# Prompt attention by pairs of heads: one value matmul for two heads, in two parts

## What was changed

Two heads (j and j + 1) of a query tile are now one unit, so there are 16. Each unit has two parts, each of which becomes ready by itself: selected keys, and then window and compressed keys. A piece is one block of 128 keys for two heads and both g (four transposes), and the value product of a block and g streams both heads: 256 columns for one loading of the values. The gated output is written for two heads at once. GpSimd scales the two heads and both g of a branch before a transpose of that branch starts. The score ring grows to 8400 columns and is placed by branch, in the place that came free longest ago; the order of query tiles changes, and each round turns four pieces where it turned four or five. The gather of early chunks stays in the middle of the stage (unit 8 of 16).

```diff
-AT_RING, AT_LEAD, AT_GROUP, AT_SLOTS = 6912, 4, 4, 5
-AT_ORDER = (0, 4, 7, 1, 6, 2, 5, 3)
+AT_RING, AT_LEAD, AT_GROUP, AT_SLOTS = 8400, 4, 4, 5
+AT_ORDER = (0, 7, 1, 6, 2, 5, 3, 4)
 AT_SHORT_FIRST = (4, 5, 6)
+AT_PARTS = ((1,), (2, 0))
...
+        self.N = 2 * NT
+        self.steps, self.last_step = [], {}
+        for w in range(self.N):
+            i = self.tile(w)
+            for part, branches in enumerate(AT_PARTS):
+                full, rest = [], []
+                for q in range(2):
+                    for br in branches:
+                        width = self.width(w, br)
+                        cuts = list(range(0, width, 512))
+                        short_first = i in AT_SHORT_FIRST and len(cuts) == 2
+                        for lo in cuts:
+                            n = min(512, width - lo)
+                            first, final = (n < 512, n == 512) if short_first else (lo == 0, lo + 512 >= width)
+                            (full if n == 512 else rest).append((w, q, br, lo, n, first, final))
+                packed = []
+                for piece in rest:
+                    for s in packed:
+                        if sum(p[4] for p in s) + piece[4] <= 512:
+                            s.append(piece)
+                            break
+                    else:
+                        packed.append([piece])
+                self.steps += packed + [[p] for p in full] if i in AT_SHORT_FIRST else [[p] for p in full] + packed
+                self.last_step[w, part] = len(self.steps) - 1
...
+        self.groups = [(w, part) for w in range(self.N) for part in range(2)]
+        self.pieces, self.group_pieces, self.last_of, self.last_piece, self.first_piece = [], {}, {}, [], []
+        for w, part in self.groups:
+            if part == 0:
+                self.first_piece.append(len(self.pieces))
+            start = len(self.pieces)
+            for br in AT_PARTS[part]:
+                self.pieces += [(w, br, t) for t in range(self.tiles(w, br))]
+                self.last_of[w, br] = len(self.pieces) - 1
+            self.group_pieces[w, part] = list(range(start, len(self.pieces)))
+            if part == 1:
+                self.last_piece.append(len(self.pieces) - 1)
...
+                        held = [h for h in taken if where["T", h[2]] >= first]
+                        at = min(self.room(n, held), key=lambda a: (self.newest(a, n, taken), a))
+                        over = [h[2] for h in taken if h[0] < at + n and at < h[1]]
+                        self.place[w, q, br, g] = at
...
-        now = queue[:AT_GROUP + (len(queue) > 8)]
+        now = queue[:AT_GROUP]
...
-EARLY_CHUNKS = 16
+EARLY_CHUNKS = 8
...
             def turn(pc):
-                n = plan.pieces[pc][0][0]
-                pe.wait_ge(scaled, 6 * n + max(2 * (3, 1, 2)[br] for _, br, t in plan.pieces[pc]))
+                w, br, t = plan.pieces[pc]
+                m = NCMP if br == 0 else P
+                pe.wait_ge(scaled, scaled_at[w, br])
                 if pc >= 2:
                     pe.wait_ge(pt_v if pc % 2 else pt_a, (pc - 2) // 2 + 1)
-                for b, (n, br, t) in enumerate(plan.pieces[pc]):
-                    m = NCMP if br == 0 else P
-                    for g in range(2):
-                        last = nc.tensor.transpose(k.ps[0:m, 4 + pc % 2, (2 * b + g) * P:(2 * b + g + 1) * P],
-                                                   region(n, br, g, t * P, m), k.ident[:])
+                for g in range(2):
+                    for q in range(2):
+                        last = nc.tensor.transpose(k.ps[0:m, 4 + pc % 2, (2 * g + q) * P:(2 * g + q + 1) * P],
+                                                   region(w, q, br, g, t * P, m), k.ident[:])
                 last.then_inc(pt_ps, 1)
 
             def values(pc):
-                n = plan.pieces[pc][0][0]
-                if pc == plan.first_of[n] and n >= 2:
-                    pe.wait_ge(gatedo, n - 1)
+                w, br, t = plan.pieces[pc]
+                m = NCMP if br == 0 else P
+                if pc == plan.first_piece[w] and w >= 2:
+                    pe.wait_ge(gatedo, w - 1)
                 pe.wait_ge(pt_v if pc % 2 else pt_a, pc // 2 + 1)
-                for b, (n, br, t) in enumerate(plan.pieces[pc]):
-                    m = NCMP if br == 0 else P
-                    for g in range(2):
-                        at = (1 + 2 * br) * P + g * HD
-                        vals = k.vc[:, half(g)] if br == 0 else k.kvtok[:, plan.first_tile(n, br) + t, at:at + HD]
-                        last = nc.tensor.matmul(k.ps[half(g), 6 + n % 2, 0:P], vals,
-                                                pt[0:m, pc % NPT, (2 * b + g) * P:(2 * b + g + 1) * P],
-                                                start=(br == 1 and t == 0), stop=(br == 0))
+                for g in range(2):
+                    at = (1 + 2 * br) * P + g * HD
+                    vals = k.vc[:, half(g)] if br == 0 else k.kvtok[:, plan.first_tile(w, br) + t, at:at + HD]
+                    last = nc.tensor.matmul(k.ps[half(g), 6 + w % 2, 0:2 * P], vals, pt[0:m, pc % NPT, 2 * g * P:2 * (g + 1) * P],
+                                            start=(br == 1 and t == 0), stop=(br == 0))
                 last.then_inc(pvd, 1)
...
+            def gate(w):
+                j, i = plan.head(w), plan.tile(w)
+                dve.wait_ge(pvd, plan.last_piece[w] + 1)
+                dst = k.zgn[:, j:j + 2, i * P:(i + 1) * P]
+                nc.vector.tensor_tensor(dst, k.ps[:, 6 + w % 2, 0:2 * P].rearrange("p (a n) -> p a n", a=2), dst, ALU.mult
+                                        ).then_inc(gatedo, 1)
...
+                pool.wait_ge(coef, e + 1)
+                for br in AT_PARTS[part]:
+                    for q in range(2):
+                        for g in range(2):
+                            at, gate = column(w, q, br, g), 8 * br + 4 * g + j + q
+                            every = region(w, q, br, g, 0, plan.width(w, br))
+                            nc.gpsimd.tensor_scalar(every, every, ls[:, at:at + 1], k.gates[:, i, gate:gate + 1], ALU.mult,
+                                                    ALU.mult).then_inc(scaled, 1)
```

More of the change, by code:

```diff
@@ L2151, in __init__ @@
             queue, waiting, ready = self.turns(s + 1, queue, waiting, ready)
-        while ready < self.N or queue or waiting:
+        while ready < len(self.groups) or queue or waiting:
             self.events.append(("R", len(self.events)))
             queue, waiting, ready = self.turns(len(self.steps) + AT_LEAD, queue, waiting, ready)
[L2156 to L2159, removed]
-                for g in range(2):
[L2161 to L2170, removed]
@@ L2171, in __init__ @@
-        where = {e: p for p, e in enumerate(self.events)}
-        for (n, br, g), m in self.freed.items():
-            first = min(s for s, parts in enumerate(self.steps) for part in parts if part[0] == n and part[1] == br)
-            assert m is None or where["T", self.last_piece[m]] < where["S", first], (n, br, g, m)
+        where = {e: p for p, e in enumerate(self.events)}
+        self.place, self.freed, taken = {}, {}, []
+        for w in range(self.N):
+            for br in (1, 2, 0):
+                for q in range(2):
+                    first = where["S", self.first_step(w, q, br)]
+                    last = self.last_of[w, br]
+                    for g in range(2):
+                        n = self.width(w, br)
+                        held = [h for h in taken if where["T", h[2]] >= first]
+                        at = min(self.room(n, held), key=lambda a: (self.newest(a, n, taken), a))
+                        over = [h[2] for h in taken if h[0] < at + n and at < h[1]]
+                        self.place[w, q, br, g] = at
+                        self.freed[w, q, br, g] = max(over) if over else None
+                        taken = [h for h in taken if not (h[0] < at + n and at < h[1])] + [(at, at + n, last)]
@@ L2176, in turns, with room, newest @@
+    def room(self, n, held):
+        found = []
+        for lo, hi in ((0, AT_RING), (AT_RING, AT_RING + 2 * NP)):
+            for at in [lo] + [h[1] for h in held if lo <= h[0] < hi]:
+                if at + n <= hi and not any(h[0] < at + n and at < h[1] for h in held):
+                    found.append(at)
+        return found
+    @staticmethod
+    def newest(at, n, taken):
+        return max((h[2] for h in taken if h[0] < at + n and at < h[1]), default=-1)
     def turns(self, s, queue, waiting, ready):
-        while ready < self.N and self.last_step[ready] + AT_LEAD <= s:
-            queue = queue + list(range(self.first_of[ready], self.last_piece[ready] + 1))
+        while ready < len(self.groups) and self.last_step[self.groups[ready]] + AT_LEAD <= s:
+            queue = queue + self.group_pieces[self.groups[ready]]
@@ L2183, in turns, with first_step, head, tile @@
         return queue[len(now):], now, ready
```

(140 more changed lines are left out.)

1 line of the change is left out of this document (removed).

## The computation

```python
s_c = einsum('btgjd,bcgd->btgjc', qg, kc) - slopes * c_dist
p_c = masked_softmax(s_c, c_mask)
o_c = einsum('btgjc,bcgd->btgjd', p_c, vc)
...
s_s = einsum('btgjd,btgnld->btgjnl', qg, k_g) - slopes * s_dist
p_s = masked_softmax(s_s, s_dist >= 0)
o_s = einsum('btgjm,btgmd->btgjd', p_s, v_g)
...
s_w = einsum('btgjd,blgd->btgjl', qg, kw) - slopes * w_dist
p_w = masked_softmax(s_w, w_mask)
o_w = einsum('btgjl,blgd->btgjd', p_w, vw)
o = g[:, :, 0] * o_c + g[:, :, 1] * o_s + g[:, :, 2] * o_w
```

## Baseline

| | |
|---|---|
| time, median of 3 runs | 1683.64 us (1683.38 to 1683.86) |
| profiled execution | 1680.46 us, span 1678.7 us |
| TensorE matmul busy | 1624.0 us, 97% of the span |
| VectorE, ScalarE, GpSimd busy | 854.6, 576.9, 396.6 us |
| first and last score matmul of the prompt's attention | 668.4 and 893.7 us |
| last value matmul of it | 911.3 us |

### Its profile

How to read it: one execution, slowest core, us unless ns; L and a number is a source line. 1 busy time by engine, 2 the same in 40 slices (tenths; PEclk the granted TensorE clock), 3 DMA queues, 4 the chain that set the end, 5 groups by cost and what they waited for, 6 DMA issues and landing times. The chain is left out here.

```text
span 1678.7 us, 45635 instructions
## 1 busy us (share of the span) xinstructions
PE 1624.0 (97%) x20051; PEld 1163.1 (69%) x20051; DVE 854.6 (51%) x1790; ACT 576.9 (34%) x1244; POOL 396.6 (24%) x455
## 2 busy tenths in 40 slices
PE   8999999999999999999999999999999999999997
PEld 6788777777777555676767889766578888445443
DVE  3433456556555354776776664541152465624344
ACT  5221344454533213666663111223312211102444
POOL 0212223333331130556444220223100032000120
PEclk9999999999999999999999999999999999999999
DMA  5112000100101314712001976468611420700001
GB/s 168 38 50 57 3 17 17 29 17 16 29 17 35 89 32 101 231 74 86 18 2 62 309 286 208 144 144 193 156 26 25 142 60 1 277 0 1 26 25 50
DMA packets 111450, 136.81 MB, mean 82 GB/s; under 512 B 42940, under 2 KB 93829, under 8 KB 106046
## 3 DMA queue, kind: packets, MB, share of 16 engines
q1 hardware_dynamic: 102002, 84.61, 17.3%
q0 software_dynamic: 9216, 49.29, 9.4%
q10 hardware_dynamic: 36, 0.01, 0.0%
HBM read 121.28 MB, written 17.15 MB: 82 GB/s over the span
## 5 line engine op out<-in xcount | busy, mean ns | idle before, releaser
L1265 PE MATMUL ps<-xnT,rw_side_w 64*64 64x344 f32 x2304 | 219.3, 459 | 1.6 <-issue 0.9
L1265 PEld LDWEIGHTS ps<-xnT,rw_side_w 64*64 64x64 f32 x2304 | 98.1, 135 | 33.6 <-issue 12.9
L2733 PE MATMUL ps<-xnT,zT 128*128 128x344 f32 x384 | 120.1, 457 | 0.0
L2447 POOL TENSOR_SCALAR probs<-probs,row_sums,gates 128x63 f32<-128x63 f32 (+6 forms) x148 | 95.6, 662 | 94.8 <-DVE row_sums L2403 94.3
L2733 PEld LDWEIGHTS ps<-xnT,zT 128*128 128x128 f32 x384 | 69.5, 190 | 33.1 <-issue 3.4
L2352 ACT ACTIVATE probs<-probs,neg_max 128x63 f32<-128x63 f32 (+6 forms) x148 | 87.5, 595 | 0.0
L2325 PE MATMUL ps<-probsT,kvtok 128*64 128x128 f32 x1056 | 75.3, 280 | 0.0
L2298 PE MATMUL ps<-kT,zT 64*128 64x512 f32 (+3 forms) x384 | 72.0, 485 | 2.5 <-DVE neg_max L2393 1.6
L2368 ACT ACTIVATE probsT<-ps 128x512 f32<-128x512 f32 (+1 forms) x80 | 45.9, 574 | 82.3 <-PE ps L2311 82.3
L3443 POOL TENSOR_TENSOR mT<-mT,gate_n 128x258 f32<-128x258 f32 x28 | 23.7, 854 | 211.7 <-DVE gate_n L3406 211.7
L2311 PE MATMUL ps<-ident,probs 128*128 128x128 f32 (+1 forms) x460 | 68.1, 279 | 4.8 <-DVE probsT L2424 3.2
(11 more groups left out here) (625 smaller groups left out, 3584.5 us busy)
## 6 DMA issues: line engine op xcount, KB each, us to landing
w_z<-in_w_in_dram SPq DMA_DIRECT2D x13, 512.0 KB, 5.0
xnT_kept<-xnT SPq DMA_DIRECT2D x1, 4128.0 KB
x_tok<-in_x_prompt_dram SPq DMA_DIRECT2D x8, 512.0 KB
rw_side_w<-in_w_in_dram SPq DMA_DIRECT2D x16, 256.0 KB, 3.3
zT<-in_w_in_dram SPq DMA_DIRECT2D x8, 512.0 KB
ring_k<-in_w_in_dram SPq DMA_DIRECT2D x8, 512.0 KB, 5.3
w_out<-in_w_out_dram SPq DMA_DIRECT2D x1, 4096.0 KB
h_tok<-in_x_prompt_dram SPq DMA_DIRECT2D x8, 512.0 KB, 8.3
```

Of the source, the lines that this page charges most:

```text
L1265: last = nc.tensor.matmul(k.ps[half(f), bank, 0:CG], w.side[half(e), g // 3 % 2, c, half(f)], k.xnT[half(e), c, third(g)], start=(phase == ...
L2447: nc.gpsimd.tensor_scalar(every, every, ls[:, at:at + 1], k.gates[:, i, gate:gate + 1], ALU.mult, ALU.mult).then_inc(scaled, 1)
L2733: ins = self.nc.tensor.matmul(self.k.ps[:, self.banks[n % nb], 0:CG], self.w[:, t % 2, c, :], self.k.xnT[:, c, g * CG:(g + 1) * CG], start ...
```

## Expected

The prediction took TensorE to bound the kernel (matmuls busy 218.4 of 227 us in the stage); 14 us less work against 2 us more waiting made a net gain of 12, so 1671.5 us, range 1659 to 1683.

## On the chip

Change in run time: +0.61%.

The changed kernel takes 1693.54 us (median of 4 runs, 1691.76 to 1695.57) against 1683.51: a ratio of 1.0061, 95% interval 1.0043 to 1.0078. It is 0.6% slower, and outside the range. In the profiled execution the whole loss lies in the changed stage, here counted from the start of its first score matmul to the start of its last value matmuls: 911.14 - 668.39 = 242.75 us before, 924.48 - 668.98 = 255.50 after, 12.75 more. The rest of the program gives 0.9 us back (spans 1678.7 and 1690.6 us).

A forecast was written before the change was run, and what follows sets the result against it.

The forecast's parts named there:

- 14 us less work for TensorE: Value product in the attention stage: 592 weight loads instead of 1184 save 8 to 23 us, taken as 14.
- 2 us more waiting: Attention stage: transposes wait until four rows of a branch are scaled instead of two, costing 2 us more.
- the value product has weight loads to save: Value product: the same columns stream with half the weight loads, 1184 records becoming 592, saving 8 to 23 us.
- rates of other matmuls with longer records: Scores at 1.88 columns a nanosecond put the value product at 81 us; the last stage's long matmul, at 2.29, 66.
- 8 to 23 us of gain: Value product in the stage: 89 us before falls to between 81 and 66 us with 256-column records.
- they had room: ScalarE (153 of 227 us busy) and VectorE (161) have room, so fewer copies and score steps help little.
- the 13 us that it read as TensorE's waiting for GpSimd: Stage before the change: TensorE already waits 13 us for GpSimd, given beside the added wait for scaling.
- the stage bounds the program there: Stage from 668 to 895 us: TensorE bounds it within a serial program, so its gain, net 12 us, reaches the end.
- the way named as the strongest to the other side: Selected keys: transposes held for further scalings, some 24 us waiting, about 1692 us; slower overall had chance 0.10.
- ten waits of 2.4 us: Ten wide groups of selected keys each hold transposes for two further scalings of about 1.2 us, some 24 us.

## Review

### Why the prediction was wrong

**The main cause.** The kernel became slower by 10 us because TensorE now waits in the changed stage, the prompt's attention: its busy time there is the same (233.3 us before, 233.2 after), its idle time rose from 9.9 to 23.1 us. The largest part is a burst on ScalarE. With two heads in a unit, one score step of query tile 7 completes eight rows at once; ScalarE takes 4.6 us for their exponentials, VectorE stands in line for the sums with a copy behind it, and TensorE waits 3.9 us for that copy, twice in the stage, and goes on at a fallen clock (0.70 and 0.73 in the 12 us around the first of them). With that tile's short steps (of fewer than 512 columns) put first, and nothing else changed, those two waits shrank to 0.18 and 0.99 us, the stage went from 255.5 to 247.2 us in one run and 250.3 in another (242.8 before the change), TensorE's idle time to 18.6 and 17.9 us, and the kernel's ratio to the one before from 1.0061 (1.0043 to 1.0078) to 1.0023 (0.9985 to 1.0061) and 1.0009 (0.9985 to 1.0032). The second part is GpSimd: the first transpose of tile 7's selected keys waits 3.3 us until four rows of 1024 columns are scaled. With GpSimd's scaling cut to 63 columns the wait was gone and the stage 2.3 us shorter, which by itself is within the 3.0 us between two runs of one kernel; with both edits it took 244.0 us.

The sum came out so. The prediction had 14 us less work for TensorE and 2 us more waiting. Measured in the stage were about 4 us less work (229.1 us busy at a mean clock of 0.99, with both edits, against 233.3 at 1.00 before), about 4 us more for the fallen clock (233.2 us at 0.97 in the changed kernel as it was made), for which the prediction had no term, and 13.2 us more waiting. The two fours are estimates from these busy times.

**The first step that failed: that the value product has weight loads to save.** The prediction read 71 ns for a record of 128 columns, compared it with rates of other matmuls with longer records, and took 8 to 23 us of gain from the difference. Before, 16 records of 128 columns took 1.09 us, which is already the 1.88 columns a nanosecond that it took from the scores as the better rate; after, 8 records of 256 take 1.08. Splitting the product again in the changed kernel gave 1.09 us for 16, and moved the stage by 0.7 us, and by -1.1 us with the two longest waits taken away. In long bursts the loads were hidden already; the columns set the time, and their number did not change. The mean of a group had mixed long bursts (68 ns a record) with short ones (4 records in 0.44 us, 110 ns each), and the short ones looked like a price of the loads. They are a price of short bursts: in the changed kernel with the product split again, eight such records for two heads take 0.65 us, not twice 0.44 (from their start to the next matmul's, at the end of the stage, 0.59 us against 0.36 for four). So the value product did shrink, from 89.2 to 83.5 us of busy time, but with the loads put back it was 84.6: only 1.1 us hang on them, and the rest came with the longer bursts. The Trainium skill ("TensorE: Matmul & The Clock Gate", section "Step-by-step: what each phase is for") says that the next weights load while the present matmul runs, if the row groups don't conflict or the load goes to a background weight buffer; the bursts of 1.09 and 1.08 us agree, and no run here shows which of the two it was.

**The second: 2 us more waiting, where 13.2 came.** The prediction looked at the mean load of ScalarE and VectorE (153 and 161 of 227 us busy) and concluded that they had room. On the mean they have; but in the 7 us around tile 7's last step ScalarE has none, and VectorE stands in line behind it. And the 13 us that it read as TensorE's waiting for GpSimd before the change were for the most part waits of the weight loads (10.2 us); the matmuls were idle for GpSimd for 2.9 us.

**What was right.** That the stage bounds the program there and is passed on to the end: it grew by 12.75 us, the profiled span by 11.9. And the way named as the strongest to the other side, transposes waiting for two more scaled rows, with 1692 us: the time came out at 1693.5. But that the number came out is luck in the main: it foresaw ten waits of 2.4 us; there is one long wait of that kind (3.3 us), and the two longest, 3.9 us each, come from ScalarE's burst, which the prediction did not have.

**What stays open.** The last wait of 2.4 us, at the end of the stage, was not taken away in any run. With both edits TensorE was still idle for 5.9 us more than before, in that wait and in several of 0.5 to 1.3 us, most of them for VectorE's copies; the stage came to within 1.3 us only because there was less work. Nor is it known why three kernels with more TensorE instructions than the changed one (the two with the product split, and one with idle transposes added) took 772.6 to 772.8 us behind the stage, where the other versions took 766 to 769; the kernel before has as many value matmuls as the split ones and took 767.6. So as a whole the split kernel was 6.9 us slower than the merged one beside it (1692.94 and 1686.05 us), though its stage was not, and a gain of merging outside the stage is not ruled out. In all three traces one wait of 2.2 to 3.3 us splits a run of equal matmuls about 220 us behind the stage, and one packet of the instruction queue (16 KB) is under way in it; whether TensorE waited for its instructions there was not tested.

### What to carry to other kernels

Before counting on fewer weight loads, compare two whole bursts in the timeline, not the mean of a group: if 16 records of 128 columns take as long as 8 of 256, longer records gain next to nothing; making short bursts longer gained more here. Equal busy time at a lower clock is less work. When units of work are made larger, look for the step in which a unit's rows all become due, and sum what each engine behind it then does in one go; spreading those rows over the steps (here the short ones first) gave back 5 to 8 of 12.8 us in the stage. A wait put down to an engine is worth a look at what that engine had already finished: here two waits in GpSimd's name came from ScalarE's burst.

### What the runs showed of the hardware

Idle TensorE time cost more than itself. After waits of 3.3 to 3.9 us the granted clock was 0.70 to 0.87 in windows of 6 us, a mix of 2.4 and 1.2 GHz, and 0.50, all at 1.2 GHz, in one window when GpSimd's work was cut; eight transposes then took 1.94 us instead of 1.06. Transposes of the unit matrix in the waits kept it at 1.00 there, and the rest of TensorE's work in the stage took 229.1 us instead of 233.2, though the first wait ended no earlier (19.3 us into the stage in both). Where the clock falls differs between runs of one kernel: 247.2 and 250.3 us for the same stage, at a mean of 0.99 and 0.97.

An instruction of VectorE that waits for ScalarE held a copy behind it whose transposes were done: it stood for 2.81 us, with TensorE idle for 3.88 behind it. The Trainium skill ("TensorE: Matmul & The Clock Gate", section "Architectural detail: the array is 16× 32×32, not 1× 128×128") calls the queues of ScalarE and VectorE strict FIFO; the trace agrees. Putting the waiting instruction behind the copy did not help (stage 260.1 us), since the work it waits for came no earlier.
